# Turning the PEER expert tiles on VectorE instead of TensorE, and a norm factor made per token

## The chip, the core and the metric

The kernel runs on one core of one Trainium2 chip. The metric is the device time of one execution in microseconds (us); lower is better. One core has a matrix engine (TensorE, PE in the profile), VectorE (DVE), ScalarE (ACT), GpSimd (POOL), and SyncE (SP), which issues nearly all DMA transfers here. The engines run their own instruction streams in order and wait for each other by semaphores.

## What is computed

512 tokens of width 1024 go through two transformer blocks in float32. Before every layer stands the root-mean-square norm, and the last layer is a PEER layer: 16,384 experts, each with one input vector `u` and one output vector `v`, of which 16 are picked for each of 8 heads and each token by product keys.

```python
def rms_norm(x, gain):
    y = x * lax.rsqrt(jnp.mean(x * x, axis=-1, keepdims=True) + EPS)
    return y * gain

def peer(xb, w_q, sub_keys, expert_u, expert_v):       # per block of tokens
    q = (xb @ w_q).reshape(PEER_BLOCK, PEER_HEADS, 2, PEER_HALF)
    s = jnp.einsum('thjd,hjkd->thjk', q, sub_keys)
    sv, si = lax.top_k(s, PEER_TOPK)
    cand = sv[:, :, 0, :, None] + sv[:, :, 1, None, :]
    cs, ci = lax.top_k(cand.reshape(...), PEER_TOPK)
    eidx = i1 * PEER_N_KEYS + i2                       # i1, i2: the two chosen keys
    g = jax.nn.softmax(cs, axis=-1)
    act = gelu(jnp.einsum('td,thkd->thk', xb, expert_u[eidx]))
    return jnp.einsum('thk,thkd->td', g * act, expert_v[eidx])
```

## The kernel before

The kernel does not gather experts. It computes the hidden value of all 16,384 experts for all tokens, and multiplies by a gate that is zero where an expert was not picked.

**Products.** A float32 operand is split in two parts that TensorE can take at its faster float32 rate: `hi`, a rounded copy made by ScalarE, and `lo = raw - hi`, made by VectorE. A product is three matmuls: hi by hi (L94), hi by lo (L95), lo by hi (L96). Every weight comes as a tile of 128x2048 values (1 MB), in two slots that alternate: SP loads `w_raw`, ScalarE writes `w_hi`, VectorE writes `w_lo` (`split_lo`, L78), TensorE multiplies and counts the tile in `tile_used`.

**The PEER layer** (`peer`) goes in four stages.

- Queries: eight tiles of `w_q`, each followed by the scores against one half of the keys. The last tile is written (3, 1) here.
- The U stage: 64 units of 256 experts. The rows of `u` arrive with experts on partitions, so they must be transposed. For each unit TensorE makes 16 transposes of 128x128 by the identity into PSUM banks 0 to 3 (`turn`, L2693), ScalarE copies `hi` out of PSUM (L2409 or, in the spread loop, L2462), VectorE subtracts to `lo` out of PSUM (`turned_lo`, L2599), TensorE makes the 48 matmuls of the unit (`hide`, banks 4 and 5), ScalarE applies GELU (L2414, L2466), and SP stores the result to `peer_hidden`. TensorE transposes unit n+1 ahead of `hide(n)`, so that ScalarE and VectorE split it during `hide(n)`.
- Beside the U stage, VectorE runs the top-k search, cut in "pieces": 8 heads of 5 parts (0 to 4). Eight of the 40 pieces run before the first unit (`EARLY`), then one in each unit up to unit 31. Part 0 of a head first ends the head before it (`finish`), which waits for ScalarE's exponential of that head's weights (`weigh`, L2403; VectorE L2540 waits).
- From unit 34 to 57 ("spread units") the gates are made: for a quad of four tokens VectorE builds eight one-hot matrices (`build`, L2609 `second`, L2611 `first`), TensorE multiplies them (`spread_quads`, L2721), ScalarE stages the product. `first` and `second` have a ring of four quads. A spread unit takes two or three quads ahead of its first half of `hide` and three between the halves, 5 or 6 in all, 128 over the 24 units. Then the V stage follows.

**What sets the order.** Each engine's order is written out by hand in its block of `peer`. In a spread unit x VectorE runs the following; the `hi_ready` wait in `turned_lo` is its only wait for the unit in work.

```python
build(o, before)
build(o, between)
turned_lo(SPREAD_AT + o * ROUND_UNITS + x + 1)
```

ScalarE's `turned_hi(n)` waits for `tile_used` to reach the count at which unit n-2 has been multiplied, since unit n takes over its slot of `w_hi`. SP reloads a slot of `w_raw` when `lo_ready` says that VectorE has read it; it has 64 units to fetch, two DMAs of 128 partitions and 512 KB each.

**The norm** (`Norm`): ScalarE squares, VectorE sums the eight chunks to one, TensorE multiplies by a matrix of ones (L352), which leaves each token's sum on all 128 partitions, and on 128x512 values VectorE adds EPS (L329), ScalarE takes the root (L312), VectorE the reciprocal (L332) and the product with input and gain (L337).

Of the kernel before, what the change touches and what calls it, by code (L numbers as in the profile page):

```python
# [23 lines left out]
P = 128  # L24
# [43 lines left out]
def split_hi(c, act, use, slot, cols=TILE):  # L68

    act.wait_ge(c.tile_loaded[slot], 32 * use + 32)  # L70
    act.wait_ge(c.tile_used, 2 * use + slot + 1)
    c.nc.scalar.copy(c.hi[:, slot, :cols], c.raw[:, slot, :cols]).then_inc(c.hi_ready, 1)  # L72
# [90 lines left out]
def setup(c, w, first):  # L163
# [4 lines left out]
    with ExitStack() as ph:  # L168
# [6 lines left out]
        loaded = [sem(c, f"in_loaded{t}") for t in range(TC)]  # L175
# [106 lines left out]
class Norm:  # L282
# [6 lines left out]
    def __init__(self, c, ph, tag, gain, h, src=None, width=T, sq=None, out_f32=None, bank=7):  # L289
# [5 lines left out]
        self.rstd = sb("rstd", [P, width])  # L295
        self.ps = c.psum[:, bank + 1 - len(self.banks):bank + 1, 0:self.banks[0][1]]
        (self.run, self.squared, self.summed, self.rooted, self.steps, self.scaled, self.hi_done,
         self.lo_done) = shared(c, "norm", ("squared", "summed", "rooted", "steps", "scaled", "hi_done", "lo_done"))
# [5 lines left out]
    def scalar(self, act, meanwhile=lambda: None):  # L304
# [7 lines left out]
        nc.scalar.activation(rstd[:, :], rstd[:, :], ACT.Sqrt).then_inc(self.rooted, 1)  # L312
# [5 lines left out]
    def vector(self, dve, meanwhile=lambda: None):  # L318
        nc, sq, rstd, run = self.c.nc, self.sq, self.rstd, self.run

        for n in range(1, 4):
# [7 lines left out]
        nc.vector.tensor_scalar(rstd[:, :].rearrange("p (b n) -> p b n", b=len(self.banks)), self.ps,  # L329
                                1.0 / D, EPS, ALU.mult, ALU.add).then_inc(self.steps, 1)  # L330
        dve.wait_ge(self.rooted, run + 1)
        nc.vector.reciprocal(rstd[:, :], rstd[:, :]).then_inc(self.steps, 1)  # L332
        dve.wait_ge(self.steps, run * self.STEPS + self.STEPS)
        dst = sq if self.out is None else self.out

        def scale(k):
            nc.vector.scalar_tensor_tensor(dst[:, k, :], self.src[:, k, :], self.gain(k), rstd[:, :], ALU.mult,  # L337
                                           ALU.mult).then_inc(self.scaled, 1)
# [10 lines left out]
    def tensor(self, pe):  # L349
        pe.wait_ge(self.steps, self.run * self.STEPS + 4)  # L350
        for b, (lo, hi) in enumerate(self.banks):
            mm = self.c.nc.tensor.matmul(self.ps[:, b, :], self.c.ones[:, :], self.sq[:, 0, lo:hi], start=True,  # L352
                                         stop=True)
        mm.then_inc(self.summed, 1)
# [1876 lines left out]

UNITS = KEYS // 2
PIECES = 5
EARLY = 8
CHOSEN_AT = (NH * PIECES - EARLY)
SPREAD_AT = CHOSEN_AT + 2
SPREAD_ROUNDS, ROUND_UNITS = 4, 6
# [4 lines left out]
ROUND_QUADS = 2 * GROUP_QUADS  # L2242
QUADS = ((2, 3), (2, 3), (3, 3), (2, 3), (2, 3), (3, 3))
# [9 lines left out]
def peer(c, gain, w_q, sub_keys, u, v, h, hidden, gates):  # L2253
# [6 lines left out]
    with ExitStack() as ph:  # L2260
# [23 lines left out]
        with ExitStack() as spread_ph:  # L2284
# [20 lines left out]
        turn_ps = ps[:, 0:4, :].rearrange("p b n -> p (b n)")  # L2305
# [3 lines left out]
        def _(sp):  # L2309
# [7 lines left out]
            def u_tile(use, j, n):  # L2317
                load_tile(c, sp, use, j, u_parts(c, j, u, n * 2))
# [4 lines left out]
            def store_hidden(n, j):  # L2323
                sp.wait_ge(c.begun, 1)
                sp.wait_ge(gelued, n + 2)
# [3 lines left out]
            def store_gates(o, p):  # L2329
                sp.wait_ge(c.begun, 1)  # L2330
                sp.wait_ge(taken, (o * 2 + p + 1) * GROUP_QUADS + 2)
                sp.dma_start(gates[bass.ds(o * 2 + p, 1)].rearrange("g p k t -> p (g k) t"), staged[:, p]
                             ).then_inc(written[p], 16)
# [14 lines left out]
            with sp.Fori(1, NH // 2) as i:  # L2348
# [3 lines left out]
            for n in range(3):  # L2352
                u_tile(uA + n // 2, n % 2, n)
# [5 lines left out]
            with sp.Fori(0, SPREAD_ROUNDS) as o:  # L2359
                for x in range(ROUND_UNITS):  # L2360
# [26 lines left out]
        def _(act):  # L2387
# [58 lines left out]
            turned_hi(0)  # L2446
            for n in range(SPREAD_AT):
# [8 lines left out]
            with act.Fori(0, SPREAD_ROUNDS) as o:  # L2456
                for x in range(ROUND_UNITS):
                    before, between = quads_of(x)
                    stage(o, before)
                    act.wait_ge(turned, o * ROUND_UNITS + (SPREAD_AT + x + 2))  # L2460
                    act.wait_ge(c.tile_used, o * ROUND_UNITS + (2 * uA + SPREAD_AT + x + 2))
                    nc.scalar.copy(c.hi[:, (x + 1) % 2, :], turn_ps).then_inc(c.hi_ready, 1)  # L2462
# [3 lines left out]
                    nc.scalar.activation(q[:, x % 2], ps[:, 4:6, :], ACT.Gelu).then_inc(gelued, 1)  # L2466
# [560 lines left out]
```

## Time and profile before

| what | value |
|---|---|
| median of 3 runs | 5112.62 us (5110.22 to 5113.08) |
| the profiled execution | 5112.5 us, span of its trace 5110.8 us |
| busy share of the span | PE 92%, PEld 77%, DVE 45%, ACT 28%, POOL 7% |
| mean granted TensorE clock | 0.946 |
| U stage | from 3434.74 us (first transpose) to 4378.34 us (first matmul of the V stage) |

The profile is one execution. PE is TensorE's matmuls, PEld its weight loads, which overlap them. A row of a timeline gives the start in us, the length in us, the engine, the line, the operation with out<-in, the shape, how many records are joined, and in brackets the idle time of that engine just before with what ended it. A row of a table of windows gives the stretch and its length, then busy us (records) of PE, PEld, DVE, ACT, POOL, the granted clock (1.00 is 2.4 GHz, 0.50 is 1.2 GHz), the DMA engines' busy share and GB/s. Matmul ends are modelled: while matmuls follow each other, each is shown longer than the distance to the next start.

### The profile page before, as it was taken

What the parts mean: (1) busy time and instruction counts of PE and PEld (TensorE: products, weight loads), DVE (VectorE), ACT (ScalarE), POOL (GpSimd) and SP (SyncE); (2) the same over time, 40 slices, a digit from 0 to 9 for tenths busy, and PEclk for the clock granted to TensorE, in tenths of its full rate; (3) what the DMA queues carried; (4) which work ended last, traced back from release to release, by engine and by line L of the source; (5) the groups of instructions that cost most, each with busy time, mean ns of one, the idle gap of its engine ahead of it and who ended that gap; (6) DMA issues with size and microseconds to landing.
All of it is one profiled execution on the core that took longest, in us unless ns stands there. A gap on an engine that the chain in (4) does not pass through costs nothing. (4 is left out here: it accounts for less than half of the span.)

```text
span 5110.8 us, 60896 instructions
## 1 busy us (share of the span) xinstructions
PE 4680.5 (92%) x23260; PEld 3922.2 (77%) x23260; DVE 2321.4 (45%) x3698; ACT 1421.5 (28%) x1441; POOL 355.4 (7%) x213
## 2 busy tenths in 40 slices
PE   8998998998996879978887799899999999999997
PEld 6886667887885668867777687678888888888886
DVE  4323234324324543224666433356665764455554
ACT  3222432213212332223333212232223333222222
POOL 0000000000000000001111000000000000233331
PEclk9998999999997689978999899999999999999999
DMA  3232012232231022221111222223333444555553
GB/s 107 96 93 70 30 41 74 96 96 87 88 101 42 0 66 93 90 57 58 50 49 41 62 75 94 76 72 125 127 126 128 156 185 168 195 195 195 191 189 114
DMA packets 446288, 511.43 MB, mean 100 GB/s; under 512 B 22104, under 2 KB 394964, under 8 KB 445156
## 3 DMA queue, kind: packets, MB, share of 16 engines
q1 hardware_dynamic: 446180, 510.01, 29.9%
q8 instruction: 65, 1.06, 0.1%
q14 instruction: 43, 0.35, 0.0%
HBM read 440.74 MB, written 69.21 MB: 100 GB/s over the span
## 5 line engine op out<-in xcount | busy, mean ns | idle before, releaser
L78 DVE TENSOR_TENSOR w_lo<-w_raw,w_hi 128x2048 fp32r<-128x2048 f32 (+2 forms) x322 | 672.0, 2089 | 1291.4 <-ACT w_hi L72 1291.4
L72 ACT CAST w_hi<-w_raw 128x2048 fp32r<-128x2048 f32 (+2 forms) x322 | 555.5, 1729 | 1130.6 <-PE psum L2738 491.6
L95 PE MATMUL psum<-h_lo_ffn,w_hi 128*128 128x512 f32 x1280 | 498.2, 389 | 0.0
L96 PE MATMUL psum<-h_hi_ffn,w_lo 128*128 128x512 f32 x1280 | 498.2, 389 | 0.0
L94 PE MATMUL psum<-h_hi_ffn,w_hi 128*128 128x512 f32 x1280 | 498.2, 389 | 0.0
L94 PE MATMUL psum<-h_hi_peer,w_hi 128*128 128x512 f32 x1120 | 445.3, 398 | 3.1 <-DVE w_lo L78 1.9
L96 PE MATMUL psum<-h_hi_peer,w_lo 128*128 128x512 f32 x1120 | 437.3, 390 | 0.0
L95 PE MATMUL psum<-h_lo_peer,w_hi 128*128 128x512 f32 x1120 | 436.4, 390 | 0.0
L2738 PE MATMUL psum<-pr_act_hi,w_lo 128*128 128x512 f32 x1024 | 398.6, 389 | 0.0
L2736 PE MATMUL psum<-pr_act_hi,w_hi 128*128 128x512 f32 x1024 | 398.6, 389 | 0.0
L2737 PE MATMUL psum<-pr_act_lo,w_hi 128*128 128x512 f32 x1024 | 398.6, 389 | 0.0
L2491 POOL TENSOR_TENSOR pr_prod<-pr_back,pr_gate 128x1024 f32<-128x1024 f32 x64 | 242.6, 3792 | 1850.8 <-DVEq L2642 1402.0
L94 PE MATMUL psum<-mix_h_hi,w_hi 128*128 128x264 f32 (+1 forms) x960 | 306.3, 319 | 55.2 <-ACT ssd_raw L1632 33.4
L95 PE MATMUL psum<-mix_h_lo,w_hi 128*128 128x264 f32 (+1 forms) x960 | 302.2, 315 | 0.0
L96 PE MATMUL psum<-mix_h_hi,w_lo 128*128 128x264 f32 (+1 forms) x960 | 301.6, 314 | 0.0
L94 PEld LDWEIGHTS psum<-h_hi_ffn,w_hi 128*128 128x128 f32 x1280 | 240.3, 188 | 49.9
L96 PEld LDWEIGHTS psum<-h_hi_ffn,w_lo 128*128 128x128 f32 x1280 | 240.3, 188 | 49.9
L95 PEld LDWEIGHTS psum<-h_lo_ffn,w_hi 128*128 128x128 f32 x1280 | 240.3, 188 | 49.7
L521 PE MATMUL psum<-a_hi_ffn,w_hi 128*128 128x512 f32 x704 | 274.0, 389 | 0.0
L522 PE MATMUL psum<-a_lo_ffn,w_hi 128*128 128x512 f32 x704 | 274.0, 389 | 0.0
L523 PE MATMUL psum<-a_hi_ffn,w_lo 128*128 128x512 f32 x704 | 274.0, 389 | 0.0
L2599 DVE TENSOR_TENSOR w_lo<-psum,w_hi 128x2048 fp32r<-128x2048 f32 x64 | 146.6, 2291 | 280.3 <-ACT w_hi L2409 224.6
(441 smaller groups left out, 8333.1 us busy)
## 6 DMA issues: line engine op xcount, KB each, us to landing
w_raw<-in_ffn_w_gate_up_dram SPq DMA_DIRECT2D x176, 512.0 KB, 4.2
w_raw<-in_peer_u_dram SPq DMA_DIRECT2D x128, 512.0 KB, 4.1
w_raw<-in_peer_v_dram SPq DMA_DIRECT2D x128, 512.0 KB, 4.3
w_raw<-in_w_in_dram SPq DMA_DIRECT2D x64, 512.0 KB, 4.4
peer_hidden<-pr_q SPq DMA_DIRECT2D x64, 512.0 KB, 2.6
peer_gates<-pr_staged SPq DMA_DIRECT2D x8, 4096.0 KB, 12.7
pr_back<-peer_hidden SPq DMA_DIRECT2D x64, 512.0 KB, 6.2
pr_gate<-peer_gates SPq DMA_DIRECT2D x64, 512.0 KB, 7.2
```

The costliest lines, as they stand in the source:

```text
L72: c.nc.scalar.copy(c.hi[:, slot, :cols], c.raw[:, slot, :cols]).then_inc(c.hi_ready, 1)
L78: c.nc.vector.tensor_tensor(c.lo[:, slot, :cols], c.raw[:, slot, :cols], c.hi[:, slot, :cols].bitcast(F32), ALU.subtract).then_inc(c.lo_re ...
L94: c.nc.tensor.matmul(out, w_hi, x_hi, start=(n == 0), stop=False)
L95: c.nc.tensor.matmul(out, w_hi, x_lo, start=False, stop=False)
L96: mm = c.nc.tensor.matmul(out, w_lo, x_hi, start=False, stop=(n == last))
L521: nc.tensor.matmul(ps[:, 4 + bank, :], w_hi[:, k, :], a_hi[:, f, :], start=first, stop=False)
L522: nc.tensor.matmul(ps[:, 4 + bank, :], w_hi[:, k, :], a_lo[:, f, :], start=False, stop=False)
L523: mm = nc.tensor.matmul(ps[:, 4 + bank, :], w_lo[:, k, :], a_hi[:, f, :], start=False, stop=final)
L2491: pool.tensor_tensor(prod[:, j].rearrange("p a (g t) -> p a g t", g=N_TG), back[:, j].rearrange("p a (g t) -> p a g t", g=N_TG), gate[:, j ...
L2736: nc.tensor.matmul(ps[:, d, :], w_hi[:, a, col], act_hi[:, j, a, :], start=start, stop=False)
L2737: nc.tensor.matmul(ps[:, d, :], w_hi[:, a, col], act_lo[:, j, a, :], start=False, stop=False)
L2738: mm = nc.tensor.matmul(ps[:, d, :], w_lo[:, a, col], act_hi[:, j, a, :], start=False, stop=stop)
```

## The change

1. **The turn moves to VectorE.** `turn(n)` is now one VectorE instruction (L2688, STREAM_TRANSPOSE) that transposes `w_raw` 128x2048 in place in blocks of 32x32. It waits for the tile and for `tile_used` at the count that ScalarE's copy waited for before (unit n-2 multiplied). TensorE's 16 transposes go. ScalarE copies `hi` in two halves of 128x1024, VectorE makes `lo` in two halves (L2695), both from SBUF.
2. **Loads and row order.** An expert tile comes in four DMAs of 32 partitions and 256 KB instead of two of 128 partitions. The rows that result are in another order than those of the normed input `h`, so `h` (hi and lo, 4 MB) is stored to DRAM after the second pair of query tiles is issued (`store_h`, 16 DMAs) and read back in that order (`reload_h`, 16 DMAs) once the last query tile, now multiplied chunk by chunk, has read each chunk; the first `hide` waits for it.
3. **PSUM.** `hide` alternates between two pairs of banks; the V stage takes its banks in another order.
4. **The units.** Ten pieces run ahead of the U stage's units instead of eight. The spread goes over 28 units of 4 or 5 quads instead of 24 of 5 or 6; `second` of a quad is one TENSOR_TENSOR of 128x512 (L2706). Two pieces run after the sixth query tile's `lo`, which moves the first `finish` ahead of the last query tile's `lo`.
5. **The norm** at width 512 (8 of 9): four matmuls of one column leave each token's sum on its own partition; EPS, root and reciprocal work on 128x4; the identity times that column (128x512) is multiplied by ones into PSUM, and the scaling reads the factor there.

The diff, cut to its core:

```diff
+            nc.vector.tensor_scalar(self.col[:, :], self.ps[:, 0, 0:TC], 1.0 / D, EPS, ALU.mult, ALU.add
+            nc.vector.reciprocal(self.col[:, :], self.col[:, :]).then_inc(self.steps, 1)
+            nc.vector.tensor_tensor(rstd[:, :].rearrange("p (t k) -> p t k", t=TC),
+                                    self.c.ident[:, :].unsqueeze(1).broadcast_to(tokens),
+                                    self.col[:, :].unsqueeze(2).broadcast_to(tokens), ALU.mult
...
+            mm(self.ps[:, 0, :], self.c.ones[:, :], self.rstd[:, :], start=True, stop=True).then_inc(self.widened, 1)
...
-EARLY = 8
+EARLY = 10
-SPREAD_ROUNDS, ROUND_UNITS = 4, 6
+SPREAD_ROUNDS, ROUND_UNITS = 2, 14
-QUADS = ((2, 3), (2, 3), (3, 3), (2, 3), (2, 3), (3, 3))
+QUADS = ((2, 2), (2, 3)) * 6 + ((2, 3), (2, 3))
...
             def u_tile(use, j, n):
-                load_tile(c, sp, use, j, u_parts(c, j, u, n * 2))
+                rows = u.rearrange("(q e) d -> e q d", e=BAND)
+                for b in range(P // BAND):
+                    dst = c.raw[b * BAND:(b + 1) * BAND, j, :].rearrange("p (q n) -> p q n", n=BAND * KD)
+                    src = rows[:, bass.ds(n * 8, 8), b * BAND * KD:(b + 1) * BAND * KD]
+                    sp.dma_start(dst, src).then_inc(c.tile_loaded[j], 16)
...
+            def turn(n):
+                j = n % 2
+                dve.wait_ge(c.tile_loaded[j], 32 * uA + 64 * (n // 2) + 64)
+                dve.wait_ge(c.tile_used, 2 * uA + n + 1)
+                V.transpose(c.raw[:, j, :], c.raw[:, j, :]).then_inc(turned, 1)
...
             for n in range(2, NH):
                 split_lo(c, dve, u0 + n // 2, n % 2)
-                piece(n - 2)
-            for p in range(NH - 2, EARLY):
+                piece(n - 2 if n < 6 else n - 1)
+                if n == 5:
+                    piece(n - 1)
+            for p in range(NH - 1, EARLY - 2):
                 piece(p)
+            turn(0)
+            piece(EARLY - 2)
+            turned_lo(0)
+            piece(EARLY - 1)
             for n in range(CHOSEN_AT):
-                turned_lo(n)
+                turn(n + 1)
                 piece(EARLY + n)
+                turned_lo(n + 1)
...
                     before, between = quads_of(x)
+                    n = SPREAD_AT + o * ROUND_UNITS + x + 1
+                    turn(n)
                     build(o, before)
+                    turned_lo(n)
                     build(o, between)
-                    turned_lo(SPREAD_AT + o * ROUND_UNITS + x + 1)
...
                     spread_quads(o, before)
-                    turn(follow, (x + 1) % 2)
                     wait_tile(c, pe, use, x % 2)
```

**The order on VectorE in the spread units.** Before, from the end of one unit's quads to the next (L2609 and L2611 make one-hots, L2599 is `turned_lo`):

```order
L2609 TENSOR_SCALAR pr_second<-iota,pr_chosen 128x128
L2611 TENSOR_SCALAR pr_first<-iota,pr_chosen 128x128
L2609 TENSOR_SCALAR pr_second<-iota,pr_chosen 128x128
L2611 TENSOR_SCALAR pr_first<-iota,pr_chosen 128x128
L2599 TENSOR_TENSOR w_lo<-psum,w_hi 128x2048 [waits hi_ready]
L2609 TENSOR_SCALAR pr_second<-iota,pr_chosen 128x128 [waits pr_spread]
L2611 TENSOR_SCALAR pr_first<-iota,pr_chosen 128x128
L2609 TENSOR_SCALAR pr_second<-iota,pr_chosen 128x128
L2611 TENSOR_SCALAR pr_first<-iota,pr_chosen 128x128
```

and in the change (L2688 is `turn`, L2706 and L2710 are `build`, L2695 is `turned_lo`):

```order
L2706 TENSOR_TENSOR pr_second<-iota,pr_chosen 128x512 [waits pr_spread]
L2710 TENSOR_SCALAR pr_first<-iota,pr_chosen 128x128 x4
L2688 STREAM_TRANSPOSE w_raw<-w_raw 128x2048 [waits tile_used,tile_loaded0]
L2706 TENSOR_TENSOR pr_second<-iota,pr_chosen 128x512 [waits pr_spread]
L2710 TENSOR_SCALAR pr_first<-iota,pr_chosen 128x128 x4
L2706 TENSOR_TENSOR pr_second<-iota,pr_chosen 128x512 [waits pr_spread]
L2710 TENSOR_SCALAR pr_first<-iota,pr_chosen 128x128 x4
L2695 TENSOR_TENSOR w_lo<-w_raw,w_hi 128x1024 [waits hi_ready]
L2695 TENSOR_TENSOR w_lo<-w_raw,w_hi 128x1024
```

The turn stands first in a unit, with its wait for `tile_used`; the quads that TensorE takes first in that unit now come behind it.

**The order on TensorE at the start of a spread unit.** Before (L2721 is `spread_quads`, L2693 the transposes, L94 to L96 `hide`):

```order
L2721 MATMUL psum<-pr_first,pr_second 128x128 [waits pr_taken,pr_built]
L2721 MATMUL psum<-pr_first,pr_second 128x128 x3
L2718 REGISTER_ALU
L2721 MATMUL psum<-pr_first,pr_second 128x128 [waits pr_taken,pr_built]
L2721 MATMUL psum<-pr_first,pr_second 128x128 x3
L2687 ISA
L2688 ISA [waits tile_loaded0]
L2693 MATMUL psum<-ident,w_raw 128x128 [waits lo_ready]
L2693 MATMUL psum<-ident,w_raw 128x128 x15
L84 REGISTER_ALU
L2786 REGISTER_ALU [waits lo_ready]
L94 MATMUL psum<-h_hi_peer,w_hi 128x512 [waits pr_gelued]
```

and in the change (L2832 is `spread_quads`):

```order
L2832 MATMUL psum<-pr_first,pr_second 128x128 [waits pr_taken,pr_built]
L2832 MATMUL psum<-pr_first,pr_second 128x128 x3
L2829 REGISTER_ALU
L2832 MATMUL psum<-pr_first,pr_second 128x128 [waits pr_taken,pr_built]
L2832 MATMUL psum<-pr_first,pr_second 128x128 x3
L84 ISA
L2900 ISA [waits lo_ready]
L94 MATMUL psum<-h_hi_peer,w_hi 128x512 [waits pr_gelued]
L95 MATMUL psum<-h_lo_peer,w_hi 128x512
```

The transposes have gone; the matmuls of the quads still come first, and still wait for VectorE (`pr_built`).

**The order on VectorE at the last query tile.** Before (L78 makes `lo` of a query tile, L2540 begins `finish(0)`):

```order
L78 TENSOR_TENSOR w_lo<-w_raw,w_hi 128x2048 [waits hi_ready,pr_steps]
L2529 TENSOR_TENSOR pr_hot<-pr_digit_f,iota 128x1024
L2533 TENSOR_TENSOR pr_hot<-pr_hot,pr_place_f 128x1024 [waits pr_steps]
L2534 TENSOR_REDUCE pr_rows<-pr_hot 128x4x16 [waits pr_steps]
L2540 TENSOR_REDUCE pr_total<-pr_weight 128x4 [waits pr_weighed,pr_steps]
L2541 RECIPROCAL pr_total<-pr_total 128x4 [waits pr_steps]
```

and in the change (L2627 begins `finish(0)`; the last row shown is the `lo` of tile (3, 1)):

```order
L2621 TENSOR_REDUCE pr_rows<-pr_hot 128x4x16 [waits pr_steps]
L2627 TENSOR_REDUCE pr_total<-pr_weight 128x4 [waits pr_weighed,pr_steps]
L2628 RECIPROCAL pr_total<-pr_total 128x4 [waits pr_steps]
L2629 TENSOR_TENSOR pr_rows<-pr_weight,pr_total 128x4x16 [waits pr_steps]
L2600 MEMSET pr_pad 128x1 [waits pr_s_taken,pr_steps]
L2604 MAX pr_val<-pr_s 128x8 x8
L2595 MEMSET pr_pad 128x1 [waits pr_steps]
L2610 MAX_INDEX pr_idx<-pr_val,pr_s 128x8 x4
L78 TENSOR_TENSOR w_lo<-w_raw,w_hi 128x2048 [waits hi_ready]
```

`lo` of tile (3, 1) came ahead of the wait for `pr_weighed`; now it comes behind it.

## Rows read from the trace of the kernel before

**Rows 1.** Windows, core 0 (columns: under the table): piece units, spread units.

```profile
3482.57:3849.55 366.98, 366.98 (x1857) 310.46 (x1856) 224.18 (x712) 100.92 (x76) 0.00 (x0) 1.00 0.33 124
3900.52:4261.00 360.48, 360.48 (x2183) 319.58 (x2182) 248.33 (x891) 121.15 (x150) 0.00 (x0) 1.00 0.43 168
```

**Rows 2.** Timeline of TensorE (start, length in us): starts of four units' transposes.

```profile
3480.67 1.91 PE L2693 MATMUL psum<-ident,w_raw 128*128 128x128 f32 x16
...
3847.89 1.91 PE L2693 MATMUL psum<-ident,w_raw 128*128 128x128 f32 x16
...
3898.85 1.91 PE L2693 MATMUL psum<-ident,w_raw 128*128 128x128 f32 x16
...
4268.82 1.91 PE L2693 MATMUL psum<-ident,w_raw 128*128 128x128 f32 x16
```

**Rows 3.** Groups by line, U stage: busy us, mean ns | idle before.

```profile
L2599 DVE TENSOR_TENSOR w_lo<-psum,w_hi 128x2048 fp32r<-128x2048 f32 x64 | 146.6, 2291 | 280.3 <-ACT w_hi L2409 224.6 <-ACT w_hi L2462 55.6
...
L2721 PE MATMUL psum<-pr_first,pr_second 128*128 128x128 f32 x1024 | 127.8, 279 | 3.2 <-DVE pr_first L2611 3.1
```

**Rows 4.** Timeline of VectorE around parts 0 to 3; idle before in brackets.

```profile
3522.56 2.29 DVE L2599 TENSOR_TENSOR w_lo<-psum,w_hi 128x2048 fp32r<-128x2048 f32 x1 [4.34 <-ACT w_hi L2409]
...
3535.17 2.29 DVE L2599 TENSOR_TENSOR w_lo<-psum,w_hi 128x2048 fp32r<-128x2048 f32 x1 [3.08 <-ACT w_hi L2409]
...
3547.82 2.29 DVE L2599 TENSOR_TENSOR w_lo<-psum,w_hi 128x2048 fp32r<-128x2048 f32 x1 [7.11 <-ACT w_hi L2409]
...
3560.50 2.29 DVE L2599 TENSOR_TENSOR w_lo<-psum,w_hi 128x2048 fp32r<-128x2048 f32 x1 [6.61 <-ACT w_hi L2409]
...
3573.15 2.29 DVE L2599 TENSOR_TENSOR w_lo<-psum,w_hi 128x2048 fp32r<-128x2048 f32 x1 [2.65 <-ACT w_hi L2409]
```

**Rows 5.** Timeline of VectorE inside one quad's one-hots.

```profile
4004.35 0.28 DVE L2609 TENSOR_SCALAR pr_second<-iota,pr_chosen 128x128 f32<-128x128 f32 x1
4004.54 0.34 DVE L2611 TENSOR_SCALAR pr_first<-iota,pr_chosen 128x128 f32<-128x128 f32 x1
4004.80 0.28 DVE L2609 TENSOR_SCALAR pr_second<-iota,pr_chosen 128x128 f32<-128x128 f32 x1
```

**Rows 6.** Windows, same columns: TensorE idle, the stretch after; both again.

```profile
3874.70:3877.78 3.08, 0.00 (x0) 0.00 (x0) 1.95 (x9) 1.10 (x2) 0.00 (x0) 1.00 0.41 170
3878.24:3881.66 3.42, 3.30 (x16) 3.00 (x15) 3.42 (x16) 0.58 (x1) 0.00 (x0) 0.50 0.00 0
3430.54:3432.88 2.34, 0.00 (x1) 0.03 (x1) 0.40 (x3) 2.21 (x3) 0.00 (x0) 1.00 0.00 0
3432.88:3434.70 1.82, 1.82 (x16) 1.82 (x17) 0.00 (x0) 0.00 (x0) 0.00 (x0) 1.00 0.00 0
```

**Rows 7.** Timeline of VectorE at the last query tile.

```profile
3408.84 2.29 DVE L78 TENSOR_TENSOR w_lo<-w_raw,w_hi 128x2048 fp32r<-128x2048 f32 x1 [4.60 <-ACT w_hi L72]
...
3420.34 0.22 DVE L2540 TENSOR_REDUCE pr_total<-pr_weight 128x4 f32<-128x64 f32 x1 [5.56 <-ACT pr_weight L2403]
...
3421.28 0.85 DVE L2517 MAX8 pr_val<-pr_s 128x8 f32<-128x128 f32 x4
```

**Rows 8.** Timeline of TensorE at the first `hide`.

```profile
3443.91 0.78 PE L94 MATMUL psum<-h_hi_peer,w_hi 128*128 128x512 f32 x1
```

**Rows 9.** Timeline of VectorE and TensorE in the norm ahead of PEER.

```profile
3313.42 0.69 DVE L325 TENSOR_TENSOR sq_peer<-sq_peer 128x512 f32<-128x512 f32 x1
3314.17 2.07 PE L352 MATMUL psum<-sq_peer,ones 128*128 128x512 f32 x2 [9.40 <-DVE sq_peer L325]
...
3317.67 3.35 DVE L332 RECIPROCAL rstd_peer<-rstd_peer 128x512 f32<-128x512 f32 x1 [0.70 <-ACT rstd_peer L312]
3321.05 1.42 DVE L337 SCALAR_TENSOR_TENSOR sq_peer<-x_t,vec,rstd_peer 128x512 f32<-128x512 f32 x2
```

**Rows 10.** DMA issues: KB each, median us from issue to landing.

```profile
w_raw<-in_peer_u_dram SPq DMA_DIRECT2D x128, 512.0 KB, 4.1
...
peer_gates<-pr_staged SPq DMA_DIRECT2D x8, 4096.0 KB, 12.7
```

More of the change, by code:

```diff
@@ L174, in setup @@
         _, turned, taken = shared(c, "rows", ("turned", "taken"), 2 + TC)
-        loaded = [sem(c, f"in_loaded{t}") for t in range(TC)]
+        loaded = c.rows_loaded = [sem(c, f"rows_loaded{t}") for t in range(TC)]
         ps = c.psum
@@ L350, in tensor @@
         pe.wait_ge(self.steps, self.run * self.STEPS + 4)
[L351 to L354, printed above, removed]
+        mm = self.c.nc.tensor.matmul
+        if self.by_token:
+            for t in range(TC):
+                ins = mm(self.ps[:, 0, t:t + 1], self.sq[:, 0, t * P:(t + 1) * P], self.c.ones[:, 0:1], start=True,
+                         stop=True)
+            ins.then_inc(self.summed, 1)
+            pe.wait_ge(self.spread, self.run + 1)
+            mm(self.ps[:, 0, :], self.c.ones[:, :], self.rstd[:, :], start=True, stop=True).then_inc(self.widened, 1)
+        else:
+            for b, (lo, hi) in enumerate(self.banks):
+                ins = mm(self.ps[:, b, :], self.c.ones[:, :], self.sq[:, 0, lo:hi], start=True, stop=True)
+            ins.then_inc(self.summed, 1)
+            pe.sem_inc(self.spread, 1)
+            pe.sem_inc(self.widened, 1)
 def norm(c, tag, gain, h, src=None, width=T, out_f32=None):
@@ L2250, in quads_of, with groups_ended_in, peer @@
     return range(at, at + a), range(at + a, at + a + b)
-def peer(c, gain, w_q, sub_keys, u, v, h, hidden, gates):
+def groups_ended_in(x):
+    before, between = quads_of(x)
+    begin, end = before.start, between.stop
+    return [g for g in range(ROUND_GROUPS) if begin < (g + 1) * GROUP_QUADS <= end]
+def peer(c, gain, w_q, sub_keys, u, v, h, hidden, gates, h_rows):
     nc = c.nc
@@ L2347, in _ @@
                 sp.sem_inc(written[j], 16)
-            with sp.Fori(1, NH // 2) as i:
+            for i in range(1, NH // 2):
                 for j in range(2):
@@ L2655, in queries @@
                 n = i * 2 + j
+                last = isinstance(i, int) and i == NH // 2 - 1 and j == 1
                 if not (isinstance(i, int) and i == 0):
@@ L2658, in queries @@
                     pe.wait_ge(q_taken, n - 1)
+                if last:
+                    jobs = wide_jobs(c, h, j)
+                    for k in range(KD):
+                        for out, pair, _ in jobs:
+                            (w_hi, w_lo), (x_hi, x_lo) = pair(k)
+                            nc.tensor.matmul(out, w_hi, x_hi, start=k == 0, stop=False)
+                            nc.tensor.matmul(out, w_hi, x_lo, start=False, stop=False)
+                            mm = nc.tensor.matmul(out, w_lo, x_hi, start=False, stop=k == KD - 1)
+                        mm.then_inc(h_free, 1)
+                    pe.sem_inc(c.tile_used, 1)
+                elif not (isinstance(i, int) and i == 0):
                     w_hi, w_lo = w_tile(c, j, KD, 256)
```

205 lines of the change are left out of this document (126 added, 79 removed).

## The prediction

> **What bounds the kernel now.** I first read the windows inside the U stage. In the units with top-k pieces TensorE is busy for all 366.98 us at granted clock 1.00, while VectorE is busy 224.18 us; in the spread units TensorE is busy for all 360.48 us, VectorE for 248.33 [rows 1]. So this stage is bound by TensorE, and what leaves TensorE there is worth its time, if VectorE, which takes it over, makes nobody wait. Unit lengths come from the starts of the transposes: 29 piece units take 367.22 us, 12.66 each; 21 spread units take 369.97 us, 17.62 each [rows 2]. The 16 transposes of a unit take 1.91 by their records [rows 2], and 1.84 off the unit when the overlap with the next matmul is left out (my choice). Thus `hide` is 12.66 - 1.84 = 10.8 to 10.9 us. A spread unit has 16/3 quads more, (17.62 - 12.66) / 5.33 = 0.93 us each. The last view is VectorE's own order, since the change puts a wait on TensorE ahead of work that TensorE needs.
>
> **What goes: the transposes.** 64 units x 1.84 = **-118 us** on TensorE, all of it on the path.
>
> **What comes: the turn.** No row shows this operation. The nearest is VectorE's subtraction of the same shape, 128x2048, 2.29 us [rows 3]. It reads two operands, the turn one, so I put the lower bound at half, 1.15 us; the upper at twice, 4.6 us, for a block order that the engine might take in two passes. I take the row itself, **2.3 us**: one value for each lane and step, like the row. The Trainium skill, "Vector Engine (DVE) Microarchitecture Reference", section 3.8 (The reshape front-end and per-opcode configuration), says that the transpose is pipelined to one element per cycle and lane; with the 0.96 GHz of "VectorE: DVE Perf Modes" that is an estimate of 2.13 us, by which the sum would be some 7 us lower, and no run here shows it yet.
>
> **Spread units.** VectorE's order is turn(n+1), first quads of unit n, `lo` of n+1, other quads of n. The turn waits until unit n-1 is multiplied. Just then TensorE, done with n-1, asks for the first quad of n, and that quad stands behind the turn. Before, builds ran up to four quads ahead, and TensorE waited in the whole stage only 3.1 us for one-hots [rows 3]. Now a unit has a serial piece: TensorE's last matmul drains, 0.2 (the overlap in its records), turn 2.3, the build of one quad, and 0.1 for two hand-overs. Build: a pair of `second` and `first` takes 0.45 us, of which `first` is 0.26 [rows 5]; four `first` make 1.04, and the wide `second` is bounded by a 128x512 TENSOR_TENSOR, 0.69 [rows 9], from above and by four old ones, 4 x 0.19 = 0.76, so 0.65. One quad is about 1.65 us. That is 0.2 + 2.3 + 1.65 + 0.1 = 4.2 us idle. The second quad is ready 1.65 after the first, TensorE needs 0.93 for one: 0.7 more. The quads between the halves lie beside 5.4 us of matmuls and are hidden. 28 units x 4.9 = 137, less the 3.1 that the old wait cost: **+134 us**. Gates are the same 128 quads in all.
>
> **The clock after these gaps.** After 3.08 us of idle TensorE the granted clock is 0.50 for 3.42 us, the 1.2 GHz level; after an idle of 2.34 us it stayed at 1.00 [rows 6]. Gaps of 4.2 are on the first side. Half speed for 3.4 us loses 1.7 us of work, of which 0.7 lies where the second quad is awaited anyway: 1.0 for each unit, **+28 us** (bounds: 0, and 28 x 1.7 = 48).
>
> **Piece units.** Each needs turn, piece and `lo` within TensorE's 10.9. Piece lengths are the distance of two `lo` less 2.2 for the `lo` and less the idle before the second: part 0 takes 12.61 - 2.2 - 3.08 = 7.3, part 3 takes 12.65 - 2.2 - 2.65 = 7.8, parts 1 and 2 together 25.33 - 4.4 - 13.72 = 7.2 [rows 4]. With 2.3 + 2.4 + 0.25 of hand-overs, part 0 gives 12.3 and part 3 12.8, over by 1.4 and 1.9; the others fit. Six heads are left in this stage: 6 x 3.3 = **+20 us**. The other units there are TensorE's.
>
> **The start.** The `lo` of the last query tile began at 3408.84; `finish(0)` waited 5.56 for ScalarE and began its sum at 3420.34 [rows 7]. Now that `lo` stands behind this wait. From 3420.34: 0.7 for three small operations, 1.7 for eight MAX8 (0.85 for four), 1.2 for four index searches (an estimate by the same rate), 2.3 for `lo`: 3426.2. Then parts 1 and 2 (7.2), turn 2.3, part 3 (7.8), `lo` of the first unit 2.4: first `hide` at 3445.9, where it was 3443.91 [rows 8]. Two transposes came ahead of that before and are counted in the 118, so the start costs 2.0 + 3.7 = 5.7. The second unit's `lo` comes behind the ninth piece (a part 4, some 6.2), turn 2.3, part 0 (7.3) and itself 2.4: 18.2 against 10.9, +7.3. Half clock after two gaps: 2 x 1.7 = 3.4. The 16 stores of `h` stand in SP's queue ahead of query tiles, the 16 reloads ahead of the third expert tile; 4 MB took 12.7 us [rows 10], so 0 to 12.7, and since a query tile lasts about 13 us I take 2.5. Together **+19 us**.
>
> **The norm.** From the matmul's start to the scaling is 6.9 us, of which the reciprocal on 128x512 is 3.35 [rows 9]. On 128x4 three small operations go at some 0.2 to 0.3 each (0.22 for a sum to 128x4 [rows 7]); a 0.69 and a second matmul of 2.07 come in. A gain of 1.0 if the four one-column matmuls take the 2.07 that the wide one took, 2.0 if half; I take 1.25, 8 norms: **-10 us** (0 to -16).
>
> **No cost.** ScalarE's two half copies (1.9 together before) lie beside the quads' builds; if that cover goes, `lo` is late by at most the overhang. The doubled PSUM banks free `hide` from GELU, which did not hold it.
>
> **Sum.** -118 + 134 + 28 + 20 + 19 - 10 = +73, on the profiled 5112.5, which is the median of the runs to 0.1 us: **5186 us**. The forecast's own bounds, clock 0 to 48, start 8 to 30, norm 0 to -16, make 5150 to 5220.
>
> **The rivals.**
> - *VectorE never holds TensorE (faster).* If the turn's wait is met early, one unit before I read it, builds stay ahead as now and all but the start is hidden: -118 + 19 - 10 = -109, **5004 us**. For it: VectorE is idle for a third of a spread unit [rows 1], and ScalarE's copy waited for the same count before without harm. Against it: nothing that TensorE needed stood behind that copy. It decides from the point where turn(n+1) starts before unit n-1 ends.
> - *The turn at half price.* At 1.15 us the spread gains 28 x 1.15 = 32, the pieces 14, the start 2: **5138 us**; the gap, 3.05, still drops the clock as in [rows 6].
> - *The turn at twice the price.* At 4.6 the spread loses 64, the pieces 42 (parts 0 and 3 2.3 more each, part 4 2.5), the start 4: **5296 us**.
> - *Late expert tiles.* A tile of two DMAs lands in 4.1 us [rows 10]; a slot is free one unit, 10.9 us, ahead of its turn. Four DMAs of 32 partitions are hidden up to that. If they took 12.7, like the 4 MB row, the 36 units outside the spread would lose 1.8 each, 65 in all: **5251 us**. 
> **How the numbers follow.** Forecast 0.70, VectorE never holds TensorE 0.09, half price 0.09, twice 0.06, late tiles 0.06. A measurement of this kernel tells about 0.2%, 10 us, from no change. The fast case is 0.09; of half price with no clock loss 0.02 falls within 10 us; the rest, 0.89, is slower. The range 5125 to 5255 holds the forecast, half price and most of late tiles, and leaves out the fast case and the doubled turn.
>
> **What would show it.** Right: in the spread units the idle of TensorE ahead of the first quad is about 4.2 us, released by VectorE's `first`; turn(n+1) starts just as the last matmul of n-1 ends; the unit lasts 19.5 to 20.5 us; the clock is below 1.00 there. Piece units alternate between 10.9 and 12 to 13 us. The turn's row is near 2.3 us. Wrong: spread units of 15 to 16 us without TensorE idle, a turn far off 2.3, or turns that wait for DMA.

## The result, and the profile after

| | before | changed |
|---|---|---|
| median | 5111.99 us (4 runs, 5110.22 to 5113.08) | 5196.40 us (4 runs, 5170.71 to 5197.08) |
| ratio | | 1.015, 95% interval 1.0118 to 1.0182 |
| the profiled execution | 5112.5 us, span 5110.8 us | 5170.71 us, span 5169.0 us |

The change makes the kernel 84 us slower; 5186 was forecast. One thing is needed to read the numbers below: in some executions of the changed kernel and its variants, this profiled one among them, the sliding-window attention, far ahead of PEER, takes 186 us instead of 213 (last section), so times are compared only where that stage is alike.

The page of the changed kernel, its first part:

```profile
span 5169.0 us, 59057 instructions
...
PE 4623.3 (89%) x22300; PEld 3855.8 (75%) x22300; DVE 2397.3 (46%) x3450; ACT 1426.2 (28%) x1503; POOL 329.8 (6%) x213
```

TensorE is busy 57 us less than before (4680.5), and the span is longer all the same: the work left, more waiting came, and the same 1024 quad matmuls are busy 170.9 us where they were 127.8 [rows 3]. By the first matmul of each stage in the two traces:

| stage | before, us | changed, us |
|---|---|---|
| first query product to first `hide` | 120.6 | 128.1 |
| first `hide` to first quad | 433.9 (34 units) | 382.3 (32 units) |
| first quad to the end of the last | 419.6 (24 units) | 590.1 (28 units) |
| from there to the V stage | 81.0 (half a unit and 6) | 48.8 (half a unit and 4) |
| V stage to the last matmul | 727.4 | 726.2 |

The groups by line and shape of the changed kernel (busy us, mean ns | idle before), which answer to [rows 3]:

```profile
L2832 PE MATMUL psum<-pr_first,pr_second 128*128 128x128 f32 x1024 | 170.9, 336 | 117.2 <-DVE pr_first L2710 117.2
...
L2695 DVE TENSOR_TENSOR w_lo<-w_raw,w_hi 128x1024 fp32r<-128x1024 f32 x128 | 152.7, 1234 | 16.0 <-ACT w_hi L2487 15.2
L2688 DVE STREAM_TRANSPOSE w_raw<-w_raw 128x2048 f32<-128x2048 f32 x63 | 145.5, 2309 | 323.9 <-PE psum L96 317.4 <-ACT pr_chosen L2502 6.5
...
L2706 DVE TENSOR_TENSOR pr_second<-iota,pr_chosen 128x512 f32<-128x512 f32 x128 | 86.4, 675 | 0.0
```

TensorE waits 117.2 us for VectorE's one-hots, where it waited 3.1; VectorE waits 317.4 us for TensorE ahead of its turns. Two engines that both wait for each other are a serial chain, not a lack of capacity. How it runs in one unit shows on VectorE's timeline:

```profile
3837.93 2.31 DVE L2688 STREAM_TRANSPOSE w_raw<-w_raw 128x2048 f32<-128x2048 f32 x1 [9.14 <-PE psum L96]
3840.17 0.65 DVE L2706 TENSOR_TENSOR pr_second<-iota,pr_chosen 128x512 f32<-128x512 f32 x1
3840.74 1.11 DVE L2710 TENSOR_SCALAR pr_first<-iota,pr_chosen 128x128 f32<-128x128 f32 x4
3841.76 0.68 DVE L2706 TENSOR_TENSOR pr_second<-iota,pr_chosen 128x512 f32<-128x512 f32 x1
```

and on TensorE's:

```profile
3841.90 3.40 PE L2832 MATMUL psum<-pr_first,pr_second 128*128 128x128 f32 x16 [4.08 <-DVE pr_first L2710]
...
3850.62 1.95 PE L2832 MATMUL psum<-pr_first,pr_second 128*128 128x128 f32 x16
...
3862.09 3.54 PE L2832 MATMUL psum<-pr_first,pr_second 128*128 128x128 f32 x16 [4.07 <-DVE pr_first L2710]
```

VectorE stands idle for 9.14 us, then turns as the last matmul of the unit before ends, and builds the first quad, which TensorE awaits for 4.08 us. The sixteen matmuls of two quads take 3.40 us at the start of the unit and 1.95 in its middle; windows of the same unit, then of 23 units, say why:

```profile
3841.90:3845.31 3.41, 3.41 (x17) 3.41 (x18) 3.41 (x7) 0.95 (x2) 0.00 (x0) 0.58 0.02 5
3845.31:3850.60 5.29, 5.29 (x24) 4.34 (x24) 3.69 (x11) 0.59 (x1) 0.00 (x0) 1.00 0.69 158
...
3841.90:4333.00 491.10, 395.54 (x1936) 339.57 (x1936) 273.96 (x590) 130.24 (x174) 0.00 (x0) 0.90 0.42 127
```

After the gap the granted clock is 0.58 over 3.41 us, mostly the 1.2 GHz level, then 1.00 again; over the spread units it is 0.90, where it was 1.00 [rows 1].

### The profile page after: what moved, and what is told of

Same layout as the page of the kernel before. It is cut to its first block and busy times, and to the rows that moved or that the text cites. A ratio compares the mean times of both kernels' runs of the same rounds, so it can differ in the third digit from the quotient of the medians.

```text
span 5169.0 us, 59057 instructions
## 1 busy us (share of the span) xinstructions
PE 4623.3 (89%) x22300; PEld 3855.8 (75%) x22300; DVE 2397.3 (46%) x3450; ACT 1426.2 (28%) x1503; POOL 329.8 (6%) x213
## 5 line engine op out<-in xcount | busy, mean ns | idle before, releaser
L78 DVE TENSOR_TENSOR w_lo<-w_raw,w_hi 128x2048 fp32r<-128x2048 f32 (+2 forms) x322 | 702.6, 2184 | 1299.4 <-ACT w_hi L72 1299.4
L96 PE MATMUL psum<-h_hi_ffn,w_lo 128*128 128x512 f32 x1280 | 498.2, 389 | 0.0
L94 PE MATMUL psum<-h_hi_ffn,w_hi 128*128 128x512 f32 x1280 | 498.2, 389 | 0.0
L94 PE MATMUL psum<-h_hi_peer,w_hi 128*128 128x512 f32 x1104 | 445.0, 403 | 27.3 <-DVE w_lo L2695 19.6
L96 PE MATMUL psum<-h_hi_peer,w_lo 128*128 128x512 f32 x1104 | 434.9, 394 | 0.0
L94 PE MATMUL psum<-mix_h_hi,w_hi 128*128 128x264 f32 (+1 forms) x960 | 306.4, 319 | 55.3 <-ACT ssd_raw L1660 33.5
L2578 POOL TENSOR_TENSOR pr_prod<-pr_back,pr_gate 128x1024 f32<-128x1024 f32 x64 | 216.4, 3382 | 1971.0 <-DVEq L2752 1499.0
L96 PE MATMUL psum<-mix_h_hi,w_lo 128*128 128x264 f32 (+1 forms) x960 | 301.8, 314 | 0.0
L2688 DVE STREAM_TRANSPOSE w_raw<-w_raw 128x2048 f32<-128x2048 f32 x64 | 147.8, 2309 | 323.9 <-PE psum L96 317.4
L94 PEld LDWEIGHTS psum<-h_hi_ffn,w_hi 128*128 128x128 f32 x1280 | 240.3, 188 | 50.1
L96 PEld LDWEIGHTS psum<-h_hi_ffn,w_lo 128*128 128x128 f32 x1280 | 240.3, 188 | 49.5
L2832 PE MATMUL psum<-pr_first,pr_second 128*128 128x128 f32 x1024 | 170.9, 336 | 117.2 <-DVE pr_first L2710 117.2
## 6 DMA issues: line engine op xcount, KB each, us to landing
peer_gates<-pr_staged SPq DMA_DIRECT2D x8, 4096.0 KB, 12.9
```

Of the source, the lines that this page charges most:

```text
L78: c.nc.vector.tensor_tensor(c.lo[:, slot, :cols], c.raw[:, slot, :cols], c.hi[:, slot, :cols].bitcast(F32), ALU.subtract).then_inc(c.lo_re ...
L94: c.nc.tensor.matmul(out, w_hi, x_hi, start=(n == 0), stop=False)
L96: mm = c.nc.tensor.matmul(out, w_lo, x_hi, start=False, stop=(n == last))
L2578: pool.tensor_tensor(prod[:, j].rearrange("p a (g t) -> p a g t", g=N_TG), back[:, j].rearrange("p a (g t) -> p a g t", g=N_TG), gate[:, j ...
L2832: mm = nc.tensor.matmul(ps[:, 6 + k % 2, t * KEYS:(t + 1) * KEYS], second[:, k % RING, t, :], first[:, k % RING, t, :], start=True, stop=True)
```

## The experiments

Each edit is to the changed kernel unless it says otherwise. The first four ask whether the order on VectorE is the cause, the amount of its work, or the loads.

### The first quads ahead of the turn

```diff
-                    turn(n)
                     build(o, before)
+                    turn(n)
                     turned_lo(n)
                     build(o, between)
```

> The changed kernel with two statements of VectorE swapped in the spread units: the first quads of unit n are built ahead of the turn of unit n+1 (then lo, then the other quads). Theory (the quads behind the turn's wait are the loss): TensorE's idle of 4.07 us ahead of the first quad goes, with it the half clock; in its place the quads between the halves come late, since turn 2.3, ScalarE's two copies 2.1, lo 2.4 and a build 1.65 end 8.6 us after the unit before, where TensorE wants them at 7.3 us: 2.0 to 2.8 us idle in the middle of each unit. Unit about 17 us, time 5196 - 28 x 5.6 + 28 x 2.4 = about 5106. Rival (VectorE simply has too much work in a unit): the unit stays at 20 to 21 us, time about 5196. Rival (expert tiles land late): also about 5196, with turns that wait for DMA.

Measured: 10 runs, six from 5104.3 to 5106.9 us, four near 5078.5 with the faster attention; the ratio to before is 0.9963 (0.9946 to 0.998). With the attention alike, about 91 us come back, 90 were expected, with not one instruction less on VectorE. TensorE in one unit of this kernel:

```profile
3852.04 1.16 PE L2832 MATMUL psum<-pr_first,pr_second 128*128 128x128 f32 x8 [1.29 <-DVE pr_first L2710]
3853.66 1.16 PE L2832 MATMUL psum<-pr_first,pr_second 128*128 128x128 f32 x8 [0.47 <-DVE pr_first L2710]
3855.29 1.16 PE L2832 MATMUL psum<-pr_first,pr_second 128*128 128x128 f32 x8 [0.47 <-DVE pr_first L2710]
...
3861.76 1.95 PE L2832 MATMUL psum<-pr_first,pr_second 128*128 128x128 f32 x16
```

The 4 us ahead of the unit have gone (the quads that follow a whole `hide`, as at 3861.76, wait for nothing), and 1.29 and twice 0.47 us stand in the middle, at the quads that now come behind turn and `lo`. "Too much work on VectorE" and "late tiles" both wanted 5196 and fall.

### The turn between the quads

```diff
-                    turn(n)
                     build(o, before)
-                    turned_lo(n)
+                    turn(n)
                     build(o, between)
+                    turned_lo(n)
```

> The changed kernel with VectorE's order in the spread units: first quads of n, turn of n+1, other quads of n, lo of n+1. Theory: nothing that TensorE needs soon stands behind the turn any more; a unit is 10.9 us of hide and 0.93 us for each quad, 14.6 or 15.5 us, against 20.2 and 21.4 measured; 28 units x 5.6 = 157 us less: about 5040. Rivals (too much work on VectorE, or late tiles): about 5196.

Measured: 5000.35 us, median of 4 runs, three of them from 4999.4 to 5000.5 with the faster attention and one of 5024.48; ratio 0.9796 (0.9771 to 0.9821). Like for like that is 170 to 172 us less than the changed kernel (5170.71 and 5196.40), the whole loss of the spread and a little more than the 157 expected. Its groups, and a window inside its spread units:

```profile
L2688 DVE STREAM_TRANSPOSE w_raw<-w_raw 128x2048 f32<-128x2048 f32 x64 | 147.8, 2309 | 145.1 <-PE psum L96 145.1
...
L2832 PE MATMUL psum<-pr_first,pr_second 128*128 128x128 f32 x1024 | 126.8, 278 | 4.3 <-DVE pr_first L2710 2.9 <-issue 1.4
```

```profile
3800.00:4200.00 400.00, 398.61 (x2228) 347.05 (x2228) 317.39 (x685) 145.36 (x200) 0.00 (x0) 1.00 0.58 177
```

The wait for one-hots falls from 117.2 to 2.9 us, with the same turns of 2.31 us and 317 of 400 us of work on VectorE. First to last quad takes 420.1 us for 28 units, where 590.1 went.

### The wait moved to ScalarE

```diff
             def turn(n):
-                dve.wait_ge(c.tile_used, 2 * uA + n + 1)
             def turned_hi(n):
                 act.wait_ge(turned, n + 1)
+                act.wait_ge(c.tile_used, 2 * uA + n + 1)
                 copy_hi(n % 2)
```

(and the same wait ahead of `copy_hi` in ScalarE's spread loop).

> The changed kernel in its own order, but the wait for tile_used, which protects the hi slot, is moved from VectorE's turn to ScalarE's copy. Theory (the wait, not the turn's length, is the loss): the turn runs as soon as the tile is there, builds stay ahead, TensorE idles no more than about 0.6 us in a unit: 28 x 5 to 5.6 = 140 to 157 us less, and in the piece units the long parts can use the slack of the short ones, up to 15 us more: 5025 to 5055. If the turn's 2.3 us in the unit were the loss, the stall would only shrink by little: above 5130.

Measured: 5039.09 us, three of 4 runs from 5039.1 to 5041.2, one 5012.5; ratio 0.9839 (0.9812 to 0.9866). The turn's place did not change, and 157 us came back, 140 of them from first to last quad: it is the wait ahead of the builds, not the turn's 2.3 us. From first to last quad 450.4 us are left, 30 more than in the order above, so a unit still loses 1.1 us. TensorE's timeline shows it as gaps of 0.47 us at the quads in the middle of the unit, which stand behind `lo` on VectorE:

```profile
4028.86 1.16 PE L2833 MATMUL psum<-pr_first,pr_second 128*128 128x128 f32 x8 [0.47 <-DVE pr_first L2711]
4030.48 1.16 PE L2833 MATMUL psum<-pr_first,pr_second 128*128 128x128 f32 x8 [0.47 <-DVE pr_first L2711]
```

0.6 had been expected. From the first `hide` to the first quad it takes 363.5 us where the changed kernel takes 382.3, the other 19: in the piece units the long parts now use the slack of the short ones.

### TensorE kept busy in the gap

```diff
+                    for _ in range(30):
+                        nc.tensor.transpose(keys_ps[:, 0:P], c.ident[:, :], c.ident[:, :])
                     spread_quads(o, before)
```

> The changed kernel with 30 transposes of the identity into a free bank on TensorE ahead of the first quads of each spread unit (their result is not used), some 3.5 us that fill the idle of 4.07 us. Theory (half clock after the gap costs about 1.0 us a unit): the granted clock stays 1.00 in the spread units, unit 19.2 to 20.2 us instead of 20.2 to 21.4, 28 x 1.0 = 28 us less: about 5168. If the clock costs nothing there (its loss lies under the wait for the second quad): within 5 us of 5196. If the filling outlasts the wait: slower than 5196.

Measured: two runs of 5136.3, two of 5162.6 us (ratio 1.0081, 1.0055 to 1.0108). Like for like 34 us less than the changed kernel, by doing more. The profile of this kernel, TensorE at a unit's start and the same window as above:

```profile
3854.73 3.44 PE L2899 MATMUL psum<-ident 128*128 128x128 f32 x30
3858.97 1.16 PE L2832 MATMUL psum<-pr_first,pr_second 128*128 128x128 f32 x8 [0.80 <-DVE pr_first L2710]
3860.59 1.16 PE L2832 MATMUL psum<-pr_first,pr_second 128*128 128x128 f32 x8 [0.47 <-DVE pr_first L2710]
```

```profile
3841.90:4333.00 491.10, 460.67 (x2788) 401.10 (x2787) 292.95 (x634) 137.52 (x184) 0.00 (x0) 1.00 0.46 140
```

The clock is 1.00 throughout, the quad of eight records takes its 1.16 us, and first to last quad falls from 590.1 to 555.4: 34.7 / 28 = 1.24 us for each gap is what the half clock cost. The transposes did not delay the quads: the first starts 3.97 us after the turn does, in this kernel (3855.00) as in the changed one (3837.93). What is left of a gap, 0.80 and 0.47, is the wait itself.

### The pieces as before

```diff
-                piece(n - 2 if n < 6 else n - 1)
-                if n == 5:
-                    piece(n - 1)
-            for p in range(NH - 1, EARLY - 2):
+                piece(n - 2)
+            for p in range(NH - 2, EARLY - 2):
```

> The changed kernel with the pieces of the query phase in the old places, so that lo of the last query tile comes ahead of finish(0) again. Theory (lo stands behind the wait for ScalarE's exponential): TensorE's 8.5 us idle ahead of the last query tile goes, and with it the half clock of that tile (12.96 instead of 11.15 us); from the first query product to the first hide 118 to 120 us instead of 128.1. Rival (ScalarE's or VectorE's other work, or the way of h through DRAM, sets the first hide anyway): 125 to 128 us. Time 8 to 10 us below the changed kernel in the first case, 0 to 3 in the other.

Measured: 5190.21 us, 4 runs (ratio 1.0152, 1.0137 to 1.0168), 6 less than the changed kernel, where 8 to 10 were expected; from the first query product to the first `hide` 118.9 us, as expected. In the changed kernel TensorE's waits there were

```profile
3390.37 0.79 PE L2775 MATMUL psum<-h_hi_peer,w_hi 128*128 128x512 f32 x1 [8.52 <-DVE w_lo L78]
...
3407.68 3.60 PE L2803 MATMUL psum<-pr_keys_t,pr_q 128*128 128x128 f32 x16 [2.34 <-ACT pr_keys_t L2474]
...
3416.66 0.79 PE L94 MATMUL psum<-h_hi_peer,w_hi 128*128 128x512 f32 x1 [5.39 <-DVE w_lo L2695]
...
3434.57 0.50 PE L94 MATMUL psum<-h_hi_peer,w_hi 128*128 128x512 f32 x1 [4.45 <-DVE w_lo L2695]
```

and with this edit only the last three are left:

```profile
3425.46 3.37 PE L2801 MATMUL psum<-pr_keys_t,pr_q 128*128 128x128 f32 x16 [2.34 <-ACT pr_keys_t L2474]
...
3435.72 0.80 PE L94 MATMUL psum<-h_hi_peer,w_hi 128*128 128x512 f32 x1 [6.88 <-DVE w_lo L2695]
...
3453.63 0.79 PE L94 MATMUL psum<-h_hi_peer,w_hi 128*128 128x512 f32 x1 [4.98 <-DVE w_lo L2695]
```

The 8.52 us ahead of the last query tile are the `lo` behind `finish(0)`. The stage gains 9.2 us, the kernel 6; where the other 3 go was not followed.

### The norm alone, and the old norm in the changed kernel

The kernel before with the class `Norm` of the change:

> The kernel before with the changed norm alone. Theory: 1.2 to 1.3 us for each of 8 norms, 10 us less: about 5102. If the reciprocal on 128x512 was hidden, 5112. If the norm is also what lets the sliding-window stage run at a higher granted clock in some executions (186 instead of 213 us), some executions come out near 5075; if not, all lie within 3 us of the median.

Measured: 5105.9 us, ratio 0.9989 (0.9979 to 0.9998): 6.7 us less than the 5112.55 of the kernel before beside it. Ten of the 11 runs lie from 5104.65 to 5108.51, the other at 18555.4. The first query product of PEER comes 8.2 us earlier (7 norms stand ahead of it, 1.2 each). The changed kernel with the class `Norm` of before:

> The changed kernel with the norm of before. Theory: 10 us more than the changed kernel in the same state of the sliding-window stage: about 5206. If the norm is what brings that stage's faster state, no execution is near 5180; if it is not, some are.

Measured: 5209.31 us, 4 runs from 5208.5 to 5210.0, 12.9 above the changed kernel. The norm is worth 7 to 13 us, which has the 10 that were taken in its middle; why the two kernels differ was not followed.

### Order, wait and pieces together

> The changed kernel with three edits: VectorE's order in the spread units as first quads, turn, other quads, lo; the wait for tile_used on ScalarE's copy; the pieces of the query phase in the old places. Theory: the gains add: 157 in the spread, 17 to 19 in the piece units, 8 to 10 at the start, against the changed kernel 182 to 186 us less where the sliding-window stage is in the same state: about 5012 in its slower state and 4986 in its faster one. If the edits share a cause, less.

Measured: 4995.64 us, median of 5 runs, four from 4995.1 to 4999.6 and one of 4971.08; ratio 0.9762 (0.9743 to 0.9782). It beats both kernels, 116 us below the one before, and is 15 us better than the sum that was expected, since that took 157 for the order, which had measured 170. The gains add: 419.8 us from first to last quad, 361.1 ahead of it, 118.8 at the start. Its VectorE and TensorE:

```profile
L2689 DVE STREAM_TRANSPOSE w_raw<-w_raw 128x2048 f32<-128x2048 f32 x64 | 147.5, 2305 | 4.1 <-DMA w_raw<-in_peer_u_dram 4.0
...
L2831 PE MATMUL psum<-pr_first,pr_second 128*128 128x128 f32 x1024 | 126.3, 277 | 4.1 <-DVE pr_first L2711 3.4 <-issue 0.7
```

Not all of the 116 us belongs to the transposes, since this kernel has the new norm too: from the first query product to the V stage it takes 948.7 us, where the kernel before takes 1055.0. So the idea of the change, to move the transposes off the engine that bounds the stage, pays 106 of its 118 us once nothing that TensorE needs stands behind a wait for TensorE.

## Why the prediction held

- **Removed transposes, -118.** In the kernel with all three edits, where the piece units have no gaps, such a unit lasts 10.88 us by the starts of `hide`; it was 12.66 [rows 2]. That is 1.78 for each unit, 114 in all. Held.
- **The turn, 2.3 us.** The row reads 2.309, the price of the row of equal shape. The estimate from the Trainium skill, "Vector Engine (DVE) Microarchitecture Reference", section 3.8, with the clock that "VectorE: DVE Perf Modes" states, was 2.13: the row lies 0.18 above it, near one element per cycle and lane. Whether the 0.18 is a fixed part, no run here shows.
- **Spread units.** Forecast: a unit of 10.9 + 4.57 x 0.93 + 4.9 + 1.0 = 21.05 us. Measured from the first quad of the first such unit to that of the last: (4377.03 - 3798.96) / 27 = 21.41. The idle was put at 4.2 with the drain of the last matmul; the row has 4.07 and 0.16 of overlap. The build, 1.65, is 1.02 for `first` and 0.6 for `second` by starts. The wait for the second quad was put at 0.7 and is 0.84: from the first quad to `hide` it takes 2.54 us in the kernel with the filled gap (3858.97 to 3861.51), 1.70 where two quads follow each other at once. The sign given for a unit, 19.5 to 20.5 us, left out the 1.0 for the clock that the sum has; units last 20.2 to 22.6.
- **The clock, +28.** Undersized: 34.7 by experiment, 1.24 in each gap, not 1.0. What was too small is the time at half clock, 3.4 us in every unit. In the unit at 3841.90 `hide` runs at 1.00; in the one at 3883.47 half clock lasts into `hide`, and its first half takes 6.60 us instead of 5.57:

```profile
3845.05:3850.62 5.57, 5.57 (x27) 4.60 (x26) 3.95 (x11) 0.59 (x1) 0.00 (x0) 1.00 0.65 151
...
3883.47:3886.90 3.43, 3.43 (x16) 3.43 (x17) 3.43 (x7) 0.95 (x2) 0.00 (x0) 0.50 1.06 459
3886.90:3893.50 6.60, 6.60 (x27) 5.37 (x27) 3.66 (x11) 0.59 (x1) 0.00 (x0) 0.83 0.89 318
```

  Unit by unit against the kernel with the filled gap, the first quads lose 22.8 us in all and the first halves of `hide` 12.1, in 16 of the 28 units.
- **Piece units, +20.** The pattern of five units shows gaps of 1.63 and 1.14 us, with the drain 1.8 and 1.3 where 1.9 and 1.4 were forecast. There are six of the first and five of the second, 17 in all: the sixth part 0, of the first of these heads, lies in the second unit, whose delay the term for the start holds too, so the sum counted it twice.

```profile
3470.76 0.49 PE L94 MATMUL psum<-h_hi_peer,w_hi 128*128 128x512 f32 x1 [1.63 <-DVE w_lo L2695]
...
3493.95 0.49 PE L94 MATMUL psum<-h_hi_peer,w_hi 128*128 128x512 f32 x1 [1.14 <-ACT pr_q L2498]
```

- **The start, +19.** The stage to the first `hide` was to cost 2.0, and 2.5 for the queue of SP; it cost 7.5. The forecast followed VectorE alone, which was ready for the first `lo` at 3407.3. What came last was ScalarE, whose copy for the first `hide` stands behind its copy of the last scores; VectorE waited 6.99 us for it:

```profile
3411.31 1.01 ACT L2478 COPY pr_s<-psum 128x1024 f32<-128x1024 f32 x1 [3.73 <-PE psum L2803]
3412.22 1.99 ACT L2487 CAST w_hi<-w_raw 128x1024 fp32r<-128x1024 f32 x2
...
3414.25 2.36 DVE L2695 TENSOR_TENSOR w_lo<-w_raw,w_hi 128x1024 fp32r<-128x1024 f32 x2 [6.99 <-ACT w_hi L2487]
```

  So it ran TensorE, ScalarE, VectorE, TensorE, and the 8.52 us idle ahead of the last query tile, which I had hidden under VectorE's pieces, counted in full. None of TensorE's gaps there is put down to a load, so the 2.5 for the queue is not shown. The second and third units last 17.91 and 12.64 us by the starts of `hide`, so the delay with both half clocks is 7.0 + 1.8 = 8.8, where 7.3 + 3.4 = 10.7 were forecast.
- **The norm, -10.** From the matmul to the scaling it now takes 3286.28 - 3280.72 = 5.6 us, before 6.9 [rows 9]. Held; the four one-column matmuls take nearly as long as the wide one did, as the low end of the bounds had it:

```profile
3280.72 1.87 PE L372 MATMUL psum<-ones,sq_peer 128*128 128x1 f32 x8 [9.40 <-DVE sq_peer L330]
...
3284.16 2.07 PE L376 MATMUL psum<-rstd_peer,ones 128*128 128x512 f32 x2 [1.58 <-DVE rstd_peer L341]
```

- **Late tiles** (rival): did not come about. By the DMA view of the changed kernel, a load of 256 KB into 32 partitions lands in 4.7 us, where 512 KB into 128 took 4.1 [rows 10], and of the turns' idle time none is put down to a load:

```profile
w_raw<-in_peer_u_dram SPq DMA_DIRECT2D x256, 256.0 KB, 4.7
```

The trace shows a single load of half the size that is not faster, which agrees; but its packets are smaller too, 1 KB where they had 4, and no run here separates the two. The tile as a whole, from the first issue to the last landing, took 6.8 us in the median where it took 4.7, not twice as long.
- **The faster rival** asked for turns that start before unit n-1 ends. They start 0.1 us after (3837.93). The experiment that moved the wait made that rival true and gave 5039, its 5004 and 1.1 us of gaps in each unit.

The sum was +73, the measured difference is +84. Against the forecast, the transposes gave 4 less, the idle ahead of the quads cost 5 more (28 x 5.07 instead of 4.9) and the clock 7 more, the start 1 more (7.5 + 3.7 + 8.8 instead of 19), the piece units 3 less, and the V stage is 1 shorter. That makes 13, with 3 either way in the norm, where 11 are to be explained. So the mechanism held, with three terms on the path 4 to 7 us off. The terms' own bounds add up to 5141 to 5227, not to the 5150 to 5220 that stand beside the sum.

## What to carry to other kernels

When work moves from a bound engine to an idle one, read what stands behind it on the receiving engine: a wait for the bound engine, put ahead of something that this engine needs next, turns two overlapping streams into a chain, and can cost more than the work saved (here 170 us against 114), with both engines idle. Put such a wait on the engine and the instruction that really needs the protected buffer (here ScalarE's copy into `w_hi`), or order the work so that what is needed first is built first. And price each gap on TensorE with the clock that comes after it.

## What the runs showed of the hardware that was not expected

A regular gap of 4.1 us cost 1.24 us more in clock, and 30 useless transposes in it, 3.44 us, made the kernel 34 us faster.

How long TensorE was idle just before does not alone decide about the clock. In the kernel before, the scores of the last query tile ran at 1.00 after 2.34 us of idle [rows 6], and the forecast took that for the side on which the clock stays; in the changed kernel the same scores, after the same 2.34 us, get a mean of 0.53, nearly all of it at 1.2 GHz:

```profile
3407.68:3410.90 3.22, 3.22 (x16) 3.22 (x16) 0.00 (x0) 0.00 (x0) 0.00 (x0) 0.53 0.02 5
```

And with the first quads ahead of the turn, where after the first unit no idle piece is above 1.7 us, the clock still fell to 0.50 in six of the spread units.

The sliding-window attention has two paces. Windows over it, of the kernel before and of the profiled execution of the changed one:

```profile
1700.00:1803.00 103.00, 87.18 (x382) 69.77 (x381) 54.76 (x78) 41.04 (x126) 2.45 (x4) 0.70 0.00 0
```

```profile
1700.00:1803.00 103.00, 82.27 (x458) 67.81 (x459) 65.64 (x84) 49.98 (x127) 3.02 (x4) 0.90 0.07 24
```

With idle pieces between short matmuls the mean granted clock over the stretch is 0.70 in the one and 0.90 in the other. From the stage's first matmul to the next feed-forward it takes 186.3 us in this execution of the changed kernel and 213.3 in the slower ones of its variants, 27 more; in the kernel before, with the old norm, 216.9. The kernel before, with the old norm and with the new, showed only the slower pace, and so did the changed kernel with the old norm (4 runs); of the variants that have both the new norm and the turn on VectorE most showed each in some executions. What decides it was not tried, and stays open.
